# Every second late panel of the first expert stage in split form, and all weight rests of the second expert stage on VectorE

**Trace summary.** One profiled execution on the slowest core, in us unless ns is written; L12 is line 12 of the kernel. 1 busy time (PEld: TensorE's weight loads), 2 busy tenths in 40 slices (PEclk: granted clock), 3 DMA queues, 4 the chain that ended last, 5 costly groups with the idle time before them and its releaser, 6 DMA issues.

```text
span 3543.2 us, 67105 instructions
## 1 busy us (share of the span) xinstructions
PE 3402.7 (96%) x20692; PEld 3084.1 (87%) x20692; DVE 2374.5 (67%) x3386; ACT 1445.5 (41%) x2544; POOL 1914.5 (54%) x1341
## 2 busy tenths in 40 slices
PE   8999999999999999999999999999999888888899
PEld 6889998999888888888979999999998666666679
DVE  6779764656788887335746487223224999999985
ACT  1244464645544444556435411100001555555554
POOL 0037674555544444444335402888886777667744
PEclk9999999999999999999999999999999999999999
DMA  5454554665676665665434657999999999899965
GB/s 179 143 162 147 158 157 136 180 205 177 209 221 221 222 197 181 193 193 152 153 123 143 204 175 224 333 329 335 331 329 351 309 310 311 308 314 311 310 208 167
DMA packets 395928, 798.23 MB, mean 225 GB/s; under 512 B 68800, under 2 KB 68928, under 8 KB 378912
## 3 DMA queue, kind: packets, MB, share of 16 engines
q1 hardware_dynamic: 344304, 630.46, 55.6%
q0 software_dynamic: 51504, 166.19, 14.4%
HBM read 779.60 MB, written 16.88 MB: 225 GB/s over the span
## 4 chain that ended last, share of the span: by engine, by line
PE 43%; DVE 26%; POOL 13%; issue 12%; DVEq 2%; DMA 1%; ACT 1%; ACTq 0%; SPq 0%; POOLq 0%
POOL gates L3095 10%; PE ps L728 7%; PE ps L721 7%; PE ps L725 7%; DVE arena L1458 5%; PE ps L688 5%; DVE wlo L2271 4%; DVE parked L1464 4%; DVE arena L1464 3%; PE ps L838 2%; PE ps L842 2%; PE ps L839 2%; DVE wlo L517 2%; DVE ps L1882 2%; DVE arena L1461 1%
## 5 line engine op out<-in xcount | busy, mean ns | idle before, releaser
L504 ACT ACTIVATE whi<-ring 128x512 fp32r<-128x512 f32 x1696 | 1059.2, 631 | 1088.4 <-PE ps L872 295.3
L517 POOL TENSOR_TENSOR wlo<-ring,whi 128x512 fp32r<-128x512 f32 x714 | 963.8, 1353 | 908.5 <-ACT whi L504 906.5
L517 DVE TENSOR_TENSOR wlo<-ring,whi 128x512 fp32r<-128x512 f32 x450 | 427.4, 968 | 381.7 <-ACT whi L504 357.2
L761 PE MATMUL ps<-arena,ring 128*128 128x192 f32 x4096 | 666.1, 326 | 0.0
L761 PEld LDWEIGHTS ps<-arena,ring 128*128 128x128 f32 x4096 | 665.5, 190 | 0.3 <-issue 0.2
L3095 POOL DMA_INDIRECT gates<-arena x192 | 350.2, 1824 | 213.4 <-DVE arena L2230 155.2
L2372 ACT ACTIVATE arena<-ps 128x256 f32<-128x256 f32 (+5 forms) x307 | 116.6, 380 | 748.4 <-PE ps L761 564.2
L742 PE MATMUL ps<-xhl,whi 128*128 128x512 f32 x1408 | 384.5, 394 | 0.0
L1458 DVE TENSOR_TENSOR arena<-arena 128x192 f32 (+11 forms) x361 | 330.4, 929 | 13.6 <-ACT arena L2372 6.3
L721 PE MATMUL ps<-xhl,whi 128*128 128x256 f32 x1856 | 306.8, 288 | 2.2 <-ACT xhl L578 1.4
L728 PE MATMUL ps<-xhl,wlo 128*128 128x256 f32 x1856 | 300.6, 284 | 4.6 <-POOL wlo L525 2.1
(11 more groups left out here) (296 smaller groups left out, 5637.5 us busy)
## 6 DMA issues: line engine op xcount, KB each, us to landing
ring<-stream SPq DMA_DIRECT2D x2380, 256.0 KB, 4.0
gates<-arena POOLq DMA_DIRECT2D x16, 768.0 KB, 4.5
arena<-gates POOLq DMA_DIRECT2D x32, 384.0 KB
gates<-arena POOLq DMA_INDIRECT x192
res<-xT SPq DMA_DIRECT2D x4, 512.0 KB, 7.2
res<-xT POOLq DMA_DIRECT2D x1, 2048.0 KB, 11.0
outT<-res POOLq DMA_DIRECT2D x1, 2048.0 KB, 9.9
parked<-outT POOLq DMA_DIRECT2D x1, 2048.0 KB, 10.9
```

The source lines that it names most:

```text
L504: act.activation(quarters(whi, g), quarters(ring[:, n % SLOTS, :], g), ACT.Copy).then_inc(w_hi, 1)
L517: eng.tensor_tensor(quarters(wlo, g), quarters(ring[:, n % SLOTS, :], g), quarters(whi, g).bitcast(F32), ALU.subtract).then_inc(done, 1)
L761: mm = pe.matmul(ps[:, p % 4, 0:TD], slot(n, k), nxe[:, k * T:k * T + TD], start=(k == 0), stop=(k == KD - 1))
```

**Timings so far.**

- profiled execution / its span: 3544.88 us / 3543.2 us
- TensorE matmul busy: 3402.7 us (96%)
- VectorE / ScalarE / GpSimd busy: 67% / 41% / 54%
- mean granted TensorE clock: 0.993
- plain `eu` matmuls (L761): busy, first and last start: 666.1 us; 2051.5 and 2720.8 us
- DMA in 2420 to 2500 us (`eu`) / 2820 to 2900 us (`ev`): 330 GB/s / 315 GB/s
- highest rate in one slice of the page (1/40 of the span): 351 GB/s
- TensorE busy in 2820 to 2900 us: 70.45 of 80 us
- VectorE busy in 2820 to 2900 us: 77.70 of 80 us

**Reference program.**

```python
act = jax.nn.gelu(jnp.einsum('tkd,td->tk', expert_u[ib], xb))
return jnp.einsum('tk,tkd->td', act * gb, expert_v[ib])
```

**Patch.** In `eu` the first 32 panels stay plain; from panel 32 on they alternate, one split and one plain. The split ones take the upper part from ScalarE one panel ahead and all four rests from VectorE, and multiply them with upper and low parts of the 192 tokens, which ScalarE and GpSimd make once. The x of the own tokens stays in four PSUM banks, where TensorE wrote it, instead of being copied to SBUF. The own dot products start with panel 32 and follow each split panel's rests, four for every three split panels; the gathered rows have three buffers instead of four. In `ev` VectorE makes all four rests of every panel, GpSimd none; a tile's low part is made one panel ahead and its gate two.

```diff
+PLAIN = 32
...
-                  ("eu", NK), ("ev", NK), ("pp", 2), ("pg", 16)):
+                  ("eu", PLAIN), ("mixed", NK - PLAIN), ("ev", NK), ("pp", 2), ("pg", 16)):
...
-            xtm = parked[:, 1024:1024 + D]
-            u_high = [parked[:, 4096 + D * k:4096 + D * (k + 1)] for k in range(2)]
+            sums = [parked[:, 1024 * (h + 1):1024 * (h + 2)] for h in range(2)]
+            u_high = parked[:, 6144:6144 + D]
+        with nc.sbuf_tensor("split_x", [P, 2, KD * TD], F32R) as split_x:
+            pass
...
-        u_rows = [*spare, *u_high]
+        nxd = nxe.rearrange("p (k t) -> p k t", t=T)[:, :, 0:TD]
+        u_rows = [*spare, u_high]
...
+            def project_halved(j, i=None):
+                n, p = PANELS["eu"] + j, OUT["eu"] + j
+                out = ps[:, p % 4, 0:TD]
+                hi, lo = ([split_x[:, part, k * TD:(k + 1) * TD] for k in range(KD)] for part in range(2))
+                pe.wait_ge(evac_done, turn(i, 4, p - 3))
+                for g in range(4):
+                    four = range(4 * g, 4 * g + 4)
+                    upper_ready(n, g, i, 2)
+                    for k in four:
+                        pe.matmul(out, block(whi, k), hi[k], start=(k == 0), stop=False)
+                    for k in four:
+                        pe.matmul(out, block(whi, k), lo[k], start=False, stop=False)
+                    quarter_ready(n, g, i, 2)
+                    for k in four:
+                        mm = pe.matmul(out, block(wlo, k), hi[k], start=False, stop=(k == KD - 1))
+                    mm.then_inc(quarter_used if g < 3 else panel_done, 1)
...
-            with pe.Fori(0, NK // 4 - 1) as i:
+            with pe.Fori(0, PLAIN // 4 - 1) as i:
                 for j in range(4, 8):
                     project_plain(j, i)
+            for q in range(4):
+                pe.wait_ge((x_lo_pool, x_lo_dve)[q % 2], XQ["eu"] // 2 + q // 2 + 1)
+            with pe.Fori(0, (NK - PLAIN) // 4) as i:
+                for j in range(PLAIN, PLAIN + 4, 2):
+                    project_halved(j, i)
+                    project_plain(j + 1, i)
...
-            for k in range(STEPS):
-                rows = u_rows[k % 4]
-                dve.wait_ge(row_in[k % 4], row_before[k % 4] + 16 * (k // 4 + 1))
-                tell("own_step", dve.tensor_tensor_reduce(rows, rows, xtm, 1.0, 0.0, ALU.mult, ALU.add, own_act[:, k:k + 1]))
+            xtm = ps[:, 4:8, :].rearrange("p b n -> p (b n)")
+            def own_dot(k):
+                b = k % len(u_rows)
+                dve.wait_ge(row_in[b], row_before[b] + 16 * (k // len(u_rows) + 1))
+                tell("own_step", dve.tensor_tensor_reduce(u_rows[b], u_rows[b], xtm, 1.0, 0.0, ALU.mult, ALU.add, own_act[:, k:k + 1]))
+            dve.wait_ge(S["route_pe"], 11)
+            turns = (NK - PLAIN) // 2
+            for m in range(turns):
+                rests_all(dve, PANELS["mixed"] + 2 * m)
+                for k in range(m * STEPS // turns, (m + 1) * STEPS // turns):
+                    own_dot(k)
...
+                                  ALU.subtract).then_inc((w_lo_pool, w_lo_dve)[g % 2], 1)
...
+            dve.wait_ge(evac_done, OUT["eu"] + 3)
+            for k in range(3):
                 gate(k)
             expert_tile(0)
-            rests(dve, PANELS["ev"])
+            rests_all(dve, PANELS["ev"])
             dve.wait_ge(S["route_act"], 2)
             L(tt(own_value, own_act, own_weight, ALU.mult))
+            expert_tile(1)
             dve.wait_ge(evac_done, OUT["eu"] + NK)
+            for h in range(2):
+                tell("own_step", dve.memset(sums[h], 0.0))
             with dve.Fori(0, NK // 8 - 1) as i:
                 tile_c.enter(i, 16)
                 N["gated"].enter(i, 8)
                 N["own_step"].enter(i, 8)
                 for k in range(1, 9):
-                    gate(k + 1, i)
-                    expert_tile(k, i)
+                    value_rest(k, 0, i)
+                    own_value_half(k - 1, i)
                     value_rest(k, 1, i)
-                    own_value_half(k - 1, i)
+                    expert_tile(k + 1, i)
+                    value_rest(k, 2, i)
...
+                    gate(k + 2, i)
                     value_rest(k, 3, i)
...
-            for c in range(4):
-                act.wait_ge(S["route_pe"], c + 8)
-                tell("route_copied", fn(xtm[:, c * BANK:(c + 1) * BANK], ps[:, 4 + c, :], ACT.Copy))
+            for q in range(4):
+                act.wait_ge(rms_out, RO[6] + q + 1)
+                c = split_x[:, 0, 4 * q * TD:4 * (q + 1) * TD].rearrange("p (k t) -> p k t", t=TD)
+                fn(c, nxd[:, 4 * q:4 * q + 4, :], ACT.Copy).then_inc(x_hi, 1)
...
+            def panel_ahead(j, i=None):
+                for g in range(4):
+                    high_quarter(act, PANELS["eu"] + j, g, i, 4, PANELS["eu"] + j - 2)
+                    if g == 2:
+                        expert(j - 2, i)
+                expert(j - 1, i)
...
+            def panel_and_tile(k, i=None):
+                for g in range(4):
+                    high_quarter(act, PANELS["ev"] + k, g, i, 4)
+                    if g == 1 and (i is not None or k + 1 < NK):
+                        expert_tile(k + 1, i)
...
-                if k >= 4:
-                    pool.wait_ge(S["own_step"], k - 3)
-                pool.indirect_dma_start(u_rows[k % 4], None, expert_rows, bass.IndirectOffsetOnAxis(ap=row_u[:, k:k + 1], axis=0)) \
-                    .then_inc(row_in[k % 4], 16)
+                b = k % len(u_rows)
+                if k >= len(u_rows):
...
+                pool.wait_ge(x_hi, XQ["eu"] + q + 1)
+                pool.tensor_tensor(lo, nxd[:, 4 * q:4 * q + 4, :], hi.bitcast(F32), ALU.subtract).then_inc((x_lo_pool, x_lo_dve)[q % 2], 1)
...
-            rests(pool, PANELS["ev"])
...
-                rests(pool, PANELS["ev"] + j)
```

More of the change, by code:

```diff
@@ L86, in _runs @@
     for a, b in zip(names, names[1:]):
-        first, end, split = PANELS[a], NPANELS if b is None else PANELS[b], 1 if a in SPLIT else 2 if a == "eu" else 0
+        first, end, split = PANELS[a], NPANELS if b is None else PANELS[b], 1 if a in SPLIT else {"eu": 2, "mixed": 3}.get(a, 0)
         if runs and runs[-1][2] == split:
@@ L109, in split_index @@
 def split_index(n):
-    return sum(min(n, end) - first for first, end, split in RUNS if split == 1 and first < n)
+    return sum(min(n, end) - first if split == 1 else (min(n, end) - first + 1) // 2
+               for first, end, split in RUNS if split in (1, 3) and first < n)
 def quarter_index(n):
-    return split_index(n) + min(max(n - PANELS["eu"], 0), NK)
+    return sum(min(n, end) - first for first, end, split in RUNS if split and first < n)
 def is_split(n):
-    return any(split == 1 and first <= n < end for first, end, split in RUNS)
+    return any(first <= n < end and (split == 1 or split == 3 and (n - first) % 2 == 0) for first, end, split in RUNS)
 def split_before(n):
@@ L130, in split_after @@
     return min(m for m in range(n + 1, NPANELS) if is_split(m))
-XQ = {name: 4 * k for k, name in enumerate(("hn", "merged", "y"))}
+XQ = {name: 4 * k for k, name in enumerate(("hn", "merged", "y", "eu"))}
 TILES = {name: KD * k for k, name in enumerate(("ffn", "mix2", "ffn2", "ple"))}
@@ L462, in two_blocks_kernel @@
         row_in, row_before = (zeroed_row0, x_back_row1, pos_row2, parked_row3), (256, 16, 16, 16)
+        u_before_v = [16 * len(range(k, STEPS, len(u_rows))) if k < len(u_rows) else 0 for k in range(4)]
         scattered = [sem(f"scattered{b}") for b in range(2)]
@@ L493, in wait_landed, with high_quarter @@
             eng.wait_ge(landed[4 * (n % SLOTS) + q], turn(i, 16 * per // SLOTS, 16 * (n // SLOTS + 1)))
-        def high_quarter(act, n, g, i=None, per=0):
-            before = split_before(n)
+        def high_quarter(act, n, g, i=None, per=0, before=None):
+            before = split_before(n) if before is None else before
             wait_landed(act, n, g, i, per)
@@ L626, in refill @@
                     return
-                if split == 2:
+                if split == 2 or split == 3:
                     for q in range(4):
-                        if q < 3:
+                        if is_split(n - 2):
+                            sp.wait_ge((w_lo_pool, w_lo_dve)[q % 2], turn(i, 2, 2 * split_index(n - 2) + q // 2 + 1))
+                        elif q < 3:
                             sp.wait_ge(quarter_used, turn(i, 6, 3 * quarter_index(n - 2) + q + 1))
@@ L857, in one @@
                     if first:
-                        pe.wait_ge(S["route_copied"], 12)
+                        pe.wait_ge(S["own_step"], STEPS)
                     parts = first_ev if first else pair_tile[k % 2]
@@ L880, in accumulate_experts, with turn_sums @@
                     one(k, end=(k == NK - 1))
-            def turn_sums(r, rows, own=None):
+            def turn_sums(r, rows, own=False):
                 for g in range(4):
@@ L889, in turn_sums @@
```

(86 more changed lines are left out.)

**Effect.** New time over old: 0.9828, so faster.

The median went from 3547.22 us to 3486.41 us (3481.55 to 3491.72, four runs); the ratio is 0.9828, with a 95% interval of 0.9809 to 0.9848. The profiled execution (3491.72 us, span 3489.9 us) is the longest of the four, so its span shows 53.3 of the 60.8 us.

| us | before | after | difference |
|---|---|---|---|
| start to the first plain `eu` matmul | 2051.5 | 2052.1 | +0.6 |
| from there to the first `ev` matmul | 672.9 | 677.0 | +4.1 |
| first `ev` panel | 6.5 | 5.5 | -1.0 |
| 127 panels on pair tiles | 686.0 | 629.0 | -57.0 |
| from there to the end | 126.3 | 126.3 | 0.0 |

A forecast was written before the change was run, and what follows sets the result against it. VectorE was taken to bound the second expert stage, TensorE and GpSimd's issue pace the first. From 3545 us, 63 us (second stage) and 10 us (first) came off: 3472 us, 3420 to 3540 us 8 times in 10.

The forecast's parts named there:

- The main cause: Second expert stage: VectorE sets the pace, slowed by GpSimd's rests beside it; half an own sum 1.80 us against 1.27.
- The second stage's size: Second expert stage: a panel falls from 5.34 to 4.85 us, 63 us gained over 126 panels.
- the step that failed: First stage: a split panel takes 4.2 us by its columns, a plain one 5.2 us; 48 us over 48 panels.
- The brake that was not needed: End of the first stage: GpSimd's issue pace holds back most of the 48 us; 10 us counted.
- the discount from 48 to 10 us: First stage: of 48 us from split panels only 10 us counted, for GpSimd's issue pace.
- the ways to slower: First stage: 192-column matmuls miss one column a cycle, or VectorE can't keep up; 144 us lost, about 3620 us; slower 0.16.
- The other: First stage: VectorE's rests and dots can't keep up beside GpSimd's descriptors; 3 us more a pair of panels, 144 us.

**Why the prediction was right in the whole and wrong in one part.**

**The main cause, as forecast.** The time fell from 3547.2 to 3486.4 us because GpSimd no longer makes weight rests beside VectorE in the second expert stage. There VectorE set the pace (busy 77.70 of 80 us), and three kinds of its instructions were stretched: in the mean half an own sum took 1797 ns before (2760 to 3380 us) and 1278 ns after (2760 to 3320 us), a gate 1102 and 350 ns, the 128x128 low part of a tile 1143 and 284 ns. Its weight rests were not (679 and 687 ns). The stage's 127 panels behind the first went from 686.0 to 629.0 us. With two of the four rests given back to GpSimd and all else kept, the half sum took 1908 ns, the stage 713.7 us and the kernel 3571.2 us; with all rests on VectorE but in the old order, 621.6 us and 3484.1 us. So it is neither the order nor the tile made a panel ahead. VectorE ran 41 more instructions in 80 us (132 for 91), and its busy time in them fell from 77.7 to 71.1 us.

The timelines of the kernel before, 2760 to 3320 us, show what ran beside them. Of its half sums, 52 with no GpSimd instruction beside them took 1.27 us, and 52 that overlap a rest and a gather of GpSimd took 2.32 us; none of these ran beside a rest alone. Gates took 1.87 us beside a rest and a gather (51 of them) and 0.35 us beside a rest alone (52). In the kernel after, all 114 half sums took 1.28 us.

**The second stage's size: 57 us instead of 63.** The prediction counted 4.5 us a panel for VectorE, 4.6 us for TensorE, and rounded up to 4.85 us because 4.6 us would ask 360 GB/s, more than any slice had shown. It came to 629.0/127 = 4.95 us at some 340 GB/s. That transfers would hold it was right: with half the bytes of each value gather the same instructions took 4.56 us a panel, TensorE was busy 80 of 80 us, and the kernel took 3441.5 us. That run does not tell the transfers' total rate from the time to refill one of the ring's two slots; 80 us of the new kernel's stage did move 352 GB/s.

**The first stage: the step that failed.** The prediction scaled a split panel's time by its columns: a quarter with 3072 columns takes 1.41 us, so one with 2304 was to give 4.2 us a panel against 5.2 us for a plain one. Those 3072 columns were four matmuls of 512 and four of 256 columns; the new matmuls have 192. They start 0.112 us apart, where matmuls of 256 columns start 0.120 us apart (0.48 us for four) and those of 128 columns 0.112 us again. So the spacing does not fall from 192 to 128 columns, and hardly from 256 to 192: a split panel takes 5.4 us, no less than a plain one at 5.2 us, and the 48 us that the columns promised were not there.

No run shows what sets the spacing of 0.112 us. The profile gives each of these matmuls' weight loads 192 ns in the mean (L783, L785 and L788), overlapping the next one.

**The brake that was not needed.** The prediction held back most of these 48 us because GpSimd's scatters and gathers were to set the end of the first stage, and kept 10 us. In fact the last gather went out at 2702.9 us, 26 us before the first matmul of the second stage at 2729.1 us, and TensorE was the limit: it was busy for all of the 450 us from 2230 to 2680 us. In the same stretch GpSimd waited 55.4 us for a dot product to free a row buffer, where before the change it waited for none. The stage became 4.1 us longer up to the second stage's first matmul. What would have held panels of 4.2 us, GpSimd or the transfers (331 GB/s in this stretch in both kernels), no run shows. With the first stage left all plain and only the second stage changed, the kernel took 3483.4 us, ratio to the kernel before 0.9822 (0.9805 to 0.9838) against 0.9828 (0.9809 to 0.9848) for the whole change: the split panels bring nothing.

Altogether 73 us were forecast and 61 measured; by the profiles it was 57 us for 63 in the second stage and a loss of some 4 for 10 in the first. That the total came so near is in part luck: the discount from 48 to 10 us, made for a limit that was not met, had already taken off most of what the split panels failed to give. Of the ways to slower that the prediction named, one was half true: it feared that matmuls on 192 columns would not run at one column a cycle. No trace here gives the length of a cycle, and no run shows that rate; by the spacings above they take 0.58 ns a column against 0.47 on 256, but at 0.112 us each a split panel is about level with a plain one and not 3 us a pair above. The other did not come: the traces show no descriptors, and beside the DMA instructions of GpSimd VectorE kept up, busy 241.8 of the 450 us.

**What to carry to other kernels.**

Before a second engine is given half of a stage's elementwise work, compare the mean duration of the busy engine's instructions with the shortest that the timeline shows for the same shape: here the mean was 1.4 times the shortest (1797 against 1270 ns), and taking the helper away was faster than its help. Price a matmul by the start-to-start spacing of its own shape, not by columns: from 256 to 192 to 128 columns the spacing went 0.120, 0.112, 0.112 us. And when the pacing engine is relieved, see what rate the transfers then need: here they took over as the limit at some 340 GB/s, 0.4 us a panel above the time with fewer bytes, when TensorE was full.

**What the runs showed of the hardware.**

GpSimd's indirect DMAs in the first stage got shorter with the own dot product reading its x from PSUM instead of SBUF. In the timeline before, a gather that starts inside a dot product takes 3.00 us; after, one that starts inside a dot product takes 1.00 us:

```profile
2700.34 2.29 DVE L2237 CUSTOM_DVE_ANT_0 arena<-arena,parked 128x2048 f32<-128x2048 f32 x1 [5.29 <-DMA arena<-expert_rows,arena]
...
2700.50 3.00 POOL L3076 DMA_INDIRECT parked<-expert_rows,arena  x1 [0.30 <-issue]
```

```profile
2688.26 2.29 DVE L2272 CUSTOM_DVE_ANT_0 parked<-parked,ps 128x2048 f32<-128x2048 f32 x1
...
2688.49 1.00 POOL L3151 DMA_INDIRECT arena<-expert_rows,arena  x1 [1.06 <-DVE arena L2272]
```

Groups by line and shape of GpSimd, 2230 to 2680 us, before and then after:

```profile
L3095 POOL DMA_INDIRECT gates<-arena x166 | 304.5, 1834 | 50.6 <-issue 50.6
L3076 POOL DMA_INDIRECT parked<-expert_rows,arena x28 | 39.7, 1416 | 8.5 <-issue 8.5
L3076 POOL DMA_INDIRECT arena<-expert_rows,arena x27 | 39.2, 1454 | 8.2 <-issue 8.2
```

```profile
L3175 POOL DMA_INDIRECT gates<-arena x171 | 277.5, 1623 | 52.1 <-issue 52.1
L3151 POOL DMA_INDIRECT arena<-expert_rows,arena x37 | 36.8, 995 | 39.6 <-DVE arena L2272 34.1 <-issue 5.5
L3151 POOL DMA_INDIRECT parked<-expert_rows,arena x19 | 18.9, 994 | 24.1 <-DVE arena L2272 21.3 <-issue 2.7
```

A scatter went from 1834 to 1623 ns in the mean and a gather from 1416 and 1454 ns (by target buffer) to 994 and 995 ns, with the dot itself at 2.28 us as before, and although VectorE now makes rests in the same stretch. Sorted by what VectorE does beside them, the timelines of this stretch point to the operand. Before, the 97 scatters with no dot beside them took 1.55 us in the mean, and the 69 that overlap one took 2.23 us, up to 3.68. After, the 29 that overlap a dot alone took 1.56 us, none above 1.59, while the 72 that overlap a weight rest alone, which reads two SBUF operands, took 1.65 us, up to 2.05. So the scatters were longest beside the dot with both operands in SBUF (2.23 us), a little longer beside the rest (1.65 us), and as short beside the dot with one operand in PSUM (1.56 us) as with no dot (1.55 us). A copy of the dot on SBUF in the new kernel was not run.

Matmuls in float32r with weights of their own start 0.112 us apart on 192 columns (kernel after) and on 128 (the run on 128 columns).
